# A decay mixer in 64x64 tiles, level by level over all blocks, with a stationary router, an early scatter and a combine by token tile

## The chip, the cores and the metric

One core of a Trainium2 chip. The metric is the device time of one execution in microseconds (us). Before the change it is 2587.63 us, the median of three runs (2585.57 to 2589.95).

## What is computed

Two layers of a streaming encoder over 544 tokens (512 of a prompt, 32 of a sample), model width 1024, in f32. Each layer normalises its input, projects it into three parallel token mixers with gates (A: latent attention; B: RWKV-7 time mixing; C: a convolution), adds them, and then sends each token through two of 16 experts. The change lies in mixer B and in the routing. Mixer B is, for each of 4 heads with a 64x64 state:

```python
def step(S, inp):
    r_t, w_t, k_t, v_t, kk_t, a_t = inp
    sa = jnp.einsum('bhij,bhj->bhi', S, -kk_t)
    S = (S * w_t[:, :, None, :] + sa[..., None] * (kk_t * a_t)[:, :, None, :]
         + v_t[..., None] * k_t[:, :, None, :])
    return S, jnp.einsum('bhij,bhj->bhi', S, r_t)
```

Routing takes the best of 4 groups and the best 2 of its 4 experts per token; each expert is `silu(h @ gate) * (h @ up) @ down` of inner width 256, weighted and summed into the token.

## The kernel before

The kernel is written in raw form: each engine has its own instruction list, engines meet at semaphores, and each list runs in the order of the code. Activations lie transposed in SBUF (`xT`, `hT`: 128 features x 8 tiles x 544 tokens). Weights for the projections come as 108 units of 512 KB per layer through a ring of six, on SP's queue. TensorE writes into the eight banks of PSUM, `PS[:, bank, :]`. In a loop over two layers the stages follow one another: modulation, convolution, mixer B, attention, merge, routing, a barrier of all engines with a branch on `fits`, and the experts.

**Mixer B** (`rwkv_pe`, `rwkv_act`, `rwkv_pool`, `rwkv_dve`). The recurrence is done in chunks of 64 tokens. Tokens are padded to 640 and cut into five blocks `p` of 128, two chunks each. VectorE prepares the scaled operands `kf`, `bf` and `ar` (L756 to L776); `ar` holds each operand twice, once for each half of the partitions (a head has 64 rows), with zeros in the other half, so that a full 128-row matmul gives one head. GpSimd clears it at L687. Then, for each block alone:

- TensorE transposes values and keys to token layout (L477 to L481) and forms the Gram products of 128x128 (L489, L492). VectorE masks them to the two diagonal 64x64 chunks and to the strict or full triangle (L790) and starts the inverse of a unit triangular matrix (`xx`) and its transpose (`xt`) (L796 to L801).
- Five levels double the size of the inverted diagonal blocks: L503 multiplies the masked matrix `mo` by `xx` into bank 7, ScalarE copies it to `tm` (L654), L517 and L521 multiply by `xt`, VectorE adds into `xx` and `xt` (L817, L821). Between L503 and L517 TensorE works one unit of the modulation (`ada_unit`, L368, sixteen records). VectorE also masks the next level's matrix (L806).
- With the inverse: L532 (`news`), ScalarE's copy L661, L539, L664, then the linear maps of the state (L545 to L567), which VectorE and ScalarE evict (L827 to L835, L668).

After all blocks the state goes through the nine chunks in a chain: two matmuls (L578) and two VectorE updates (L843) per chunk. Then outputs (L587), a sum (L850), and a group norm (L856 on).

**Routing** (`route_pe`, `route_act`, `route_pool`, `route_dve`). When all of `hT` is there (bias by ScalarE, L342 and L344), TensorE forms 20 router logits per token with `hT` as the stationary operand: five token tiles by eight slices (L1473). It then transposes `hT` to token layout in ten halves (L1490), which ScalarE copies to `htok` (L1503). VectorE picks group and experts in small dependent steps (L1521 to L1554, `both` marks the pairs), TensorE ranks the pairs (L1486), and VectorE computes the weights of the combine, then a slot per pair (L1573) and `fits`, whether no expert has over 128 tokens (L1582). After the barrier the sparse branch runs (`sparse_pool`, `sparse_sp`, `sparse_pe`, `sparse_act`, `sparse_dve`): GpSimd scatters the tokens to DRAM with ten indirect DMAs (L1726), and SP waits for all of them before it loads expert 0's tokens. TensorE transposes them (L1758), and so on for 16 experts (L1770, L1782, L1796). At the end GpSimd gathers the results by ten indirect DMAs (L1734). ScalarE waits for all ten and scales one half (L1850); VectorE makes the weighted sums of all five tiles (L1889), TensorE transposes them (L1807), VectorE updates `xT` with 40 operations (L1895).

## Time and profile before

| what | value |
|---|---|
| median of the runs | 2587.63 us |
| the profiled execution: its own time | 2586.04 us |
| its span, first to last instruction | 2584.2 us |
| TensorE busy, matmul | 2100.9 us, 81% |
| TensorE busy, weight load | 1582.7 us, 61% |
| VectorE busy | 879.5 us, 34% |
| ScalarE busy | 447.8 us, 17% |
| GpSimd busy | 138.9 us, 5% |
| mean granted TensorE clock | 0.879 |
| HBM traffic | 114 GB/s over the span |

All times and rows below come from that one profiled execution. A matmul of f32 appears as two records, each with a weight load (PEld) of its own; matmuls are pipelined, so the duration of a group `xN` is the time from the start of its first to the end of its last. "idle before <- X" is how long the engine stood still ahead of the group and what it waited for. The granted clock is a share of 2.4 GHz; 0.50 is the lower of its two levels. L numbers are lines of the kernel before.

### The profile page before, as it was taken

Reading aid. Unit: us, or ns where it says so; the run is one execution under the profiler, and the core shown is the slowest. Engines: PE = TensorE matmul, PEld = TensorE weight load, DVE = VectorE, ACT = ScalarE, POOL = GpSimd, SP = SyncE. Lnnn points to the kernel's source line nnn. Section 1 sums busy time; section 2 is a strip of 40 time slices with the busy share of each in tenths; the row PEclk is TensorE's granted clock in tenths of the full one; section 3 lists DMA queues with packets and bytes.
Section 4 is the critical chain, followed back from the end, with each engine's and each line's share of the span. In section 5 each row is a group of like instructions: output and inputs, shape, how many; then the busy total and the mean of one; then the engine's idle time right before and its main releaser. Section 6 shows DMA issues by size and latency. Waiting matters only on the chain. (4 is left out here: it accounts for less than half of the span.)

```text
span 2584.2 us, 29580 instructions
## 1 busy us (share of the span) xinstructions
PE 2100.9 (81%) x12121; PEld 1582.7 (61%) x12121; DVE 879.5 (34%) x1621; ACT 447.8 (17%) x978; POOL 138.9 (5%) x112
## 2 busy tenths in 40 slices
PE   4987888796799994989379778878878999858883
PEld 3765776545699983444158567765457999734431
DVE  1556444214322332111217554542233233321113
ACT  1112110012321221111110211100132212211111
POOL 0010000301000001000100100011100000010001
PEclk9987998897799995999679789988888999869996
DMA  6351111200022223688345311111001222238862
GB/s 252 128 200 34 50 50 35 72 26 1 9 82 82 82 94 123 255 311 321 127 172 205 115 38 62 58 37 46 26 1 32 84 82 80 100 126 323 315 247 104
DMA packets 67401, 296.44 MB, mean 115 GB/s; under 512 B 12208, under 2 KB 13296, under 8 KB 58416
## 3 DMA queue, kind: packets, MB, share of 16 engines
q1 hardware_dynamic: 52480, 255.67, 27.8%
q10 hardware_dynamic: 9776, 20.86, 2.1%
q0 software_dynamic: 4992, 17.83, 1.9%
q8 instruction: 102, 1.67, 0.3%
q14 instruction: 51, 0.42, 0.1%
HBM read 247.97 MB, written 46.35 MB: 114 GB/s over the span
## 5 line engine op out<-in xcount | busy, mean ns | idle before, releaser
L359 PE MATMUL PS<-s_hT,s_ring 128*128 128x272 f32 x1088 | 261.3, 404 | 25.0 <-issue 15.6
L359 PEld LDWEIGHTS PS<-s_hT,s_ring 128*128 128x128 f32 x1088 | 213.3, 197 | 71.2 <-issue 16.1
L1770 PE MATMUL PS<-s_arena 128*128 128x512 f32 x512 | 233.7, 611 | 17.7 <-DMA s_arena<-moe_gu 15.1
L1294 PE MATMUL PS<-s_x_hi,s_w_hi 128*128 128x272 f32 x1024 | 217.7, 294 | 11.7 <-ACT s_w_hi L1272 6.6
L1294 PE MATMUL PS<-s_x_hi,s_w_lo 128*128 128x272 f32 x1024 | 214.0, 291 | 0.0
L1294 PE MATMUL PS<-s_x_lo,s_w_hi 128*128 128x272 f32 x1024 | 213.6, 291 | 0.0
L1770 PEld LDWEIGHTS PS<-s_arena 128*128 128x128 f32 x512 | 97.2, 195 | 135.0 <-issue 132.3
L1281 DVE TENSOR_TENSOR s_w_lo<-s_ring,s_w_hi 128x1024 fp32r<-128x1024 f32 x64 | 78.4, 1225 | 294.6 <-ACT s_w_hi L1272 294.6
L1294 PEld LDWEIGHTS PS<-s_x_hi,s_w_hi 128*128 128x128 f32 x1024 | 164.4, 191 | 13.8 <-issue 6.8
L1294 PEld LDWEIGHTS PS<-s_x_lo,s_w_hi 128*128 128x128 f32 x1024 | 163.6, 192 | 0.0
L1294 PEld LDWEIGHTS PS<-s_x_hi,s_w_lo 128*128 128x128 f32 x1024 | 162.0, 191 | 0.0
L368 PE MATMUL PS<-s_ring,s_silu_c 128*32 128x128 f32 x1536 | 81.1, 358 | 52.3 <-DMA s_ring<-wstream 51.5
L1326 PE MATMUL PS<-s_arena,s_ring 128*128 128x272 f32 x512 | 119.9, 392 | 0.0
L1796 PE MATMUL PS<-s_arena 128*128 128x512 f32 x256 | 115.4, 594 | 2.9 <-ACT s_arena L1836 2.9
L1326 PEld LDWEIGHTS PS<-s_arena,s_ring 128*128 128x128 f32 x512 | 96.3, 190 | 18.8
L1870 DVE SCALAR_TENSOR_TENSOR s_arena<-s_arena,PS 128x256 f32<-128x256 f32 x32 | 13.5, 421 | 249.1 <-ACT s_arena L1826 249.1
L368 PEld LDWEIGHTS PS<-s_ring,s_silu_c 128*32 128x32 f32 x1536 | 51.0, 140 | 73.0 <-DMA s_ring<-wstream 62.1
L311 POOL TENSOR_TENSOR s_rs<-s_rs_in,s_minus_half 128x5 f32<-128x5 f32 (+2 forms) x13 | 27.7, 2128 | 1204.3 <-DVE s_rs_in L303 1102.8
L1758 PE MATMUL PS<-s_cst,s_arena 128*128 128x128 f32 x256 | 36.3, 287 | 66.9 <-DMA s_arena<-xs_d 66.9
L503 PE MATMUL PS<-s_arena 128*128 128x128 f32 x400 | 63.3, 307 | 33.1 <-DVE s_arena L806 33.1
L2117 DVE SCALAR_TENSOR_TENSOR s_arena<-s_arena,s_prm 128x574 f32<-128x574 f32 x120 | 87.4, 805 | 0.0
L1354 ACT ACTIVATE s_arena<-PS 128x272 f32<-128x272 f32 x96 | 32.9, 395 | 313.9 <-PE PS L1294 313.9
(334 smaller groups left out, 2929.4 us busy)
## 6 DMA issues: line engine op xcount, KB each, us to landing
s_ring<-wstream SPq DMA_DIRECT2D x216, 512.0 KB, 3.6
s_arena<-moe_gu SPq DMA_DIRECT2D x32, 2048.0 KB, 12.2
s_arena<-moe_dn SPq DMA_DIRECT2D x32, 1024.0 KB, 5.8
xs_d<-s_arena SPq DMA_DIRECT2D x32, 512.0 KB, 6.7
s_arena<-xs_d SPq DMA_DIRECT2D x32, 512.0 KB, 7.8
ys_d<-s_arena ACTq DMA_DIRECT2D x32, 512.0 KB, 8.7
s_arena<-qup SPq DMA_DIRECT2D x2, 1152.0 KB, 4.9
s_xT<-x SPq DMA_DIRECT2D x1, 2176.0 KB, 8.4
```

Source lines behind the costliest of these rows:

```text
L311: nc.gpsimd.tensor_tensor(rs[:, 0:n], rs_in[:, 0:n], minus_half[:, 0:n], ALU.pow).then_inc(s["rs"], 1)
L359: ins = nc.tensor.matmul(PS[0:rows, 2 * pair + h, 0:HALF], w[:, k, :], hT[:, k, h * HALF:(h + 1) * HALF], start=(k == 0), stop=(k == DT - 1))
L368: ins = nc.tensor.matmul(PS[g:g + 32, bank, col:col + P], silu_c[:, k, :], w[:, k, :], start=(k < 4), stop=(k >= 4), skip_group_check=True)
L503: ins = nc.tensor.matmul(PS[:, 7, h * P:(h + 1) * P], mo[:, h, :], xx[:, h, :], start=True, stop=True)
L1281: nc.vector.tensor_tensor(w_lo[:, j % 2], w, w_hi[:, j % 2], ALU.subtract).then_inc(g_["w_lo"], 1)
L1294: ins = nc.tensor.matmul(PS[:, 2 * pair + h, 0:HALF], w[:, j % 2, k, :], v[:, k, h * HALF:(h + 1) * HALF], start=(k == 0 and n == 0), stop ...
L1326: ins = nc.tensor.matmul(PS[:, 2 * (n % 4) + h, 0:HALF], w[:, k, :], branch(j - 3, k)[:, h * HALF:(h + 1) * HALF], start=(k == lo), stop=( ...
L1354: nc.scalar.activation(th[t % 2][:, b, h * HALF:(h + 1) * HALF], PS[:, 2 * (n % 4) + h, 0:HALF], ACT.Tanh, scale=0.5).then_inc(g_["th"], 1)
L1758: ins = nc.tensor.transpose(PS[:, k // 4, (k % 4) * P:(k % 4 + 1) * P], xe[e % 2][:, k * P:(k + 1) * P], ident)
L1770: ins = nc.tensor.matmul(PS[:, 2 + e % 2, :], xeT[e % 2][:, k, :], gu_w[e % 2][:, k, :], start=(k == 0), stop=(k == DT - 1))
L1796: ins = nc.tensor.matmul(PS[:, 5 + h, :], pactT[e % 2][:, k, :], dn_w[e % 2][:, k, 512 * h:512 * h + 512], start=(k == 0), stop=(k == 1))
L2117: ins = nc.vector.scalar_tensor_tensor(cy[:, t, :], cb[:, t, k:k + CYW], tap, cy[:, t, :], ALU.mult, ALU.add)
```

## The change

In mixer B every product becomes products of 64x64 tiles: operands are addressed by half of the partitions (in the Gram products `half(g)` of the input picks the head and `half(e)` of the output the chunk; in the levels both are `half(e)`), so the zeros and the second copy in `ar` go, and `gr`, `xx`, `tm`, `mo`, `et`, `zp` and `st` hold 64-wide tiles. All five blocks go through a level before the next level starts. The masks `mo` and the start of `xt` move from VectorE to GpSimd. The twenty units of the modulation are placed between the steps of a level, with a turn and a wait for `mod_ready` in each. After the levels the blocks' linear parts are interleaved (`news(p)`, `linear(p - 1)`, `tokens(p + 1)`, `solved(p)`). In the state chain each pair of heads has its own semaphore step, and the outputs of a chunk follow its state at once.

In routing the router's weights are the stationary operand (32 columns, padded), four column groups by `k % 4`, a matmul as soon as a slice of `hT` is biased; a small matmul with `pick20` sums the groups and turns the logits to token layout. Slots are computed ahead of the combine's weights, at a stride of 544 rows per expert, and GpSimd scatters in `route_pool`, ahead of the barrier. Row numbers for the gather are computed after the branch. In the combine ScalarE waits for the two gathers of a token tile instead of for all ten. The core of the diff (the dense branch and all layouts of buffers are left out):

```diff
+                for j, src in ((0, bf), (1, kf)):
+                    for t in range(2):
+                        for e in range(2):
+                            for g in range(2):
+                                o = 256 * j + 128 * t
+                                ins = nc.tensor.matmul(PS[half(e), b + g, o:o + 128].rearrange("p (k n) -> p k n", k=2),
+                                                       src[half(g), t, chunk(p, e)], ar[half(g), t, :, chunk(p, e)],
+                                                       start=True, stop=True)
+                ins.then_inc(q["gram"], 1)
...
+                for t in range(2):
+                    for e in range(2):
+                        for g in range(2):
+                            ins = nc.tensor.matmul(PS[half(e), 4 + b + g, 64 * t:64 * t + 64],
+                                                   ar[half(g), t, 0, chunk(p, e)], bf[half(g), t, chunk(p, e)],
+                                                   start=True, stop=True)
+                ins.then_inc(q["gram"], 1)
...
+            def level_t(lv, p):
+                pe.wait_ge(q["mo"], masked(lv, p))
+                if lv:
+                    pe.wait_ge(q["xe"], level_step(lv - 1, p))
+                else:
+                    pe.wait_ge(q["gm"], TT)
+                    pe.wait_ge(q["x0"], p + 1)
+                if p >= 2:
+                    pe.wait_ge(q["te"], level_step(lv, p - 2))
+                for m in range(4):
+                    for e in range(2):
+                        ins = nc.tensor.matmul(PS[half(e), p % 2, 64 * m:64 * m + 64],
+                                               mo[half(e), p, lv % 2, 64 * m:64 * m + 64],
+                                               xx[half(e), p, 0, 64 * m:64 * m + 64], start=True, stop=True)
+                ins.then_inc(q["t"], 1)
+
+            def level_x(lv, p):
+                pe.wait_ge(q["te"], level_step(lv, p))
+                if lv == 0:
+                    pe.wait_ge(q["x0"], TT)
+                for side in range(2):
+                    if side == 0 and lv == 4:
+                        continue
+                    for m in range(4):
+                        for e in range(2):
+                            xt_m = xx[half(e), p, 1, 64 * m:64 * m + 64]
+                            tm_m = tm[half(e), p % 4, 64 * m:64 * m + 64]
+                            o = 256 * side + 64 * m
+                            ins = nc.tensor.matmul(PS[half(e), 2 + p, o:o + 64], tm_m if side else xt_m,
+                                                   xt_m if side else tm_m, start=True, stop=True)
+                ins.then_inc(q["x"], 1)
...
+            for lv in range(5):
+                level_t(lv, 0)
+                level_t(lv, 1)
+                if lv:
+                    ada_group_turn(lv - 1)
+                level_t(lv, 2)
+                level_x(lv, 0)
+                level_t(lv, 3)
+                level_x(lv, 1)
+                if lv:
+                    pe.wait_ge(mod_ready, 2 + lv)
+                ada_unit(U_AD3 + 4 * lv, 7, 0)
+                level_t(lv, 4)
+                ada_unit(U_AD3 + 4 * lv + 1, 7, P)
+                level_x(lv, 2)
+                ada_unit(U_AD3 + 4 * lv + 2, 7, 2 * P)
+                level_x(lv, 3)
+                ada_unit(U_AD3 + 4 * lv + 3, 7, 3 * P)
+                level_x(lv, 4)
+            ada_group_turn(4)
...
+            def news(p):
+                pe.wait_ge(q["tpe"], 4 * p + 1)
+                if p:
+                    pe.wait_ge(q["nve"], p)
+                else:
+                    pe.wait_ge(q["xe"], level_step(4, 0))
+                for h in range(4):
                     for e in range(2):
-                        ins = nc.tensor.matmul(PS[:, 1, (2 + t) * P:(3 + t) * P], ar[:, t, e, co], ident,
-                                               start=(e == 0), stop=(e == 1))
-                ins.then_inc(q["tp"], 1)
-
+                        ins = nc.tensor.matmul(PS[half(e), 2, 64 * h:64 * h + 64], g_(p, e, 1, h, 0), tok_h(p, 0, e, h),
+                                               start=True, stop=True)
+                ins.then_inc(q["nv"], 1)
+
+            def solved(p):
+                pe.wait_ge(q["nve"], p + 1)
+                pe.wait_ge(q["tpe"], 4 * p + 4)
+                pe.wait_ge(q["xe"], level_step(4, max(p, 1)))
...
+            def linear(p):
+                pe.wait_ge(q["wue"], 2 * p + 1)
+                if p:
+                    pe.wait_ge(q["line"], 3 * p)
+                else:
+                    pe.wait_ge(q["xe"], TT * 5)
+                w = lambda e, a, h: wn[half(e), p % 2, a, h, :]
...
-                                               start=False, stop=True)
+                        for g in range(2):
+                            h = 2 * t + g
+                            nc.tensor.matmul(PS[half(g), 4 + e, 64 * t:64 * t + 64], w(e, 0, h), tok_h(p, 1, e, h),
+                                             start=True, stop=True)
...
+            tokens(0)
+            for p in range(TT):
+                news(p)
+                if p:
+                    linear(p - 1)
+                if p + 1 < TT:
+                    tokens(p + 1)
+                solved(p)
+            linear(TT - 1)
...
+            def outputs(c):
                 p, e = c // 2, c % 2
                 for t in range(2):
-                    for r in range(2):
-                        ins = nc.tensor.matmul(PS[64 * e:64 * e + 64, p, t * P:(t + 1) * P],
-                                               ar[:, t, 2 + r, c * 64:(c + 1) * 64], st[:, c if c < 8 else 9, t, :],
-                                               start=(r == 0), stop=(r == 1))
+                    for g in range(2):
+                        b, o = (g, (2 * p + t) * 64) if c < 8 else (2 + g, 64 * t)
+                        ins = nc.tensor.matmul(PS[half(e), b, o:o + 64], ar[half(g), t, 1, chunk(p, e)],
+                                               st[half(g), c if c < 8 else 9, t, :], start=True, stop=True)
                 ins.then_inc(q["y_mm"], 1)
+
+            for n in range(9):
+                c = (n - 1) % 9
+                for t in range(2):
+                    if n:
+                        pe.wait_ge(q["st"], 2 * (n - 1) + t + 1)
+                    for g in range(2):
+                        ins = nc.tensor.matmul(PS[half(g), 6 + t, 0:64], et[half(g), c // 2, c % 2, t, :],
+                                               st[half(g), c if c < 8 else 9, t, :], start=True, stop=True)
+                    ins.then_inc(q["st_mm"], 1)
+                outputs(n - 1 if n else 8)
...
+            for lv in range(5):
+                for p in range(TT):
+                    act.wait_ge(q["t"], level_step(lv, p))
+                    if p == 4:
+                        act.wait_ge(q["x"], level_step(lv, 0))
+                    elif lv:
+                        act.wait_ge(q["x"], level_step(lv - 1, p or 4))
+                    nc.scalar.copy(tm[:, p % 4, :], PS[:, p % 2, 0:256]).then_inc(q["te"], 1)
...
+            for p in range(TT):
+                pool.wait_ge(q["gm"], p + 1)
+                ch.link(nc.gpsimd.tensor_tensor(two(xx[:, p, 1, :]), strict(p), each4(c_("first_t")), ALU.mult))
+                nc.gpsimd.tensor_tensor(two(xx[:, p, 1, :]), two(xx[:, p, 1, :]), each4(ident64), ALU.add)\
+                    .then_inc(q["mo"], 1)
+                nc.gpsimd.tensor_tensor(two(mo[:, p, 0, :]), strict(p), each4(c_("levels")[:, 0:64]), ALU.mult)\
+                    .then_inc(q["mo"], 1)
+            for lv in range(1, 5):
+                for p in range(TT):
+                    if lv >= 2:
+                        pool.wait_ge(q["t"], level_step(lv - 2, p))
+                    nc.gpsimd.tensor_tensor(two(mo[:, p, lv % 2, :]), strict(p),
+                                            each4(c_("levels")[:, 64 * lv:64 * lv + 64]), ALU.mult).then_inc(q["mo"], 1)
...
+                nc.vector.tensor_tensor(gr[:, p, :, :, :, :, :].rearrange("p g j t k n -> p (g j t) (k n)"),
+                                        PS[:, b:b + 2, :].rearrange("p g (a n) -> p (g a) n", n=128),
+                                        c_("gram").unsqueeze(1).to_broadcast([P, 8, 128]), ALU.mult)\
+                    .then_inc(q["gm"], 1)
...
+                    nc.vector.tensor_tensor(xx[:, p, o:2, :].rearrange("p a n -> p (a n)"),
+                                            xx[:, p, o:2, :].rearrange("p a n -> p (a n)"),
+                                            PS[:, 2 + p, 256 * o:512], ALU.add).then_inc(q["xe"], 1)
...
+            for k in range(DT):
+                pe.wait_ge(nm["n1"]["out"], 2 * DT + 2 * k + 2)
+                g = 32 * (k % 4)
+                for h in range(2):
+                    ins = nc.tensor.matmul(PS[g:g + 32, 1 + h, 0:HALF], router_w[:, k, :],
+                                           hT[:, k, h * HALF:(h + 1) * HALF], start=(k < 4), stop=(k >= 4),
+                                           skip_group_check=True)
+            ins.then_inc(late["parts"][0], 1)
+            for n in range(4):
+                if n == 2:
+                    late_wait(pe, "parts_out", 2)
+                    for i in range(TT):
+                        m = P if i < 4 else TS
+                        ins = nc.tensor.matmul(PS[0:m, 0, 20 * i:20 * i + 20], lgT[:, i * P:i * P + m], c_("pick20"),
+                                               start=True, stop=True)
+                    ins.then_inc(e_["logit"], 1)
+                turn_token(n)
+            for n in range(4, 2 * TT):
+                pe.wait_ge(e_["hte"], n - 3)
                 if n == 8:
...
+            late_wait(act, "parts", 1)
+            nc.scalar.copy(lgT[:, 0:HALF], PS[:, 1, 0:HALF]).then_inc(late["parts_out"][0], 1)
...
+            pool.wait_ge(e_["hte"], 2 * TT)
+            late_wait(pool, "slots", 1)
+            for i in range(TT):
+                m = P if i < 4 else TS
+                for j in range(2):
+                    nc.gpsimd.indirect_dma_start(d["xs_d"], bass.IndirectOffsetOnAxis(ap=slot_i[0:m, j, i:i + 1], axis=0),
+                                                 htok[0:m, i, :], None).then_inc(s_scat, 16)
...
+            dve.wait_ge(e_["rank"], 1)
+            ch.link(V.tensor_tensor(pos[:, 0:4, :], PS[:, 1, 0:64].rearrange("p (i n) -> p i n", i=4),
+                                    c_("slot0").unsqueeze(1).to_broadcast([P, 4, NE]), ALU.add))
+            ch.link(V.tensor_tensor(pos[:, 4, :], PS[:, 1, 64:80], c_("slot0"), ALU.add))
+            for j in range(2):
+                ch.link(V.tensor_tensor(both_f[:, :, :], flat16(j), pos[:, :, :], ALU.mult))
+                ch.link(V.tensor_reduce(slot[:, j, :], both_f[:, :, :], AX_X, ALU.add))
+            V.tensor_copy(slot_i[:, :, :], slot[:, :, :]).then_inc(late["slots"][0], 1)
...
-            act.wait_ge(s_gath, t0 + 160)
             for i in range(TT):
                 m = P if i < 4 else TS
+                act.wait_ge(s_gath[i], t0 + 32)
...
+            ch.link(V.tensor_tensor(pos[:, :, :], pos[:, :, :], c_("row0").unsqueeze(1).to_broadcast([P, TT, NE]),
+                                    ALU.add))
+            for j in range(2):
+                ch.link(V.tensor_tensor(flat16(j), flat16(j), pos[:, :, :], ALU.mult))
+                ch.link(V.tensor_reduce(slot[:, j, :], flat16(j), AX_X, ALU.add))
+            V.tensor_copy(row_i[:, :, :], slot[:, :, :]).then_inc(p_s["rows"], 1)
```

## Rows read from the trace of the kernel before

**Rows 1.** Windows: start:end, width, busy PE, PEld, DVE, ACT, POOL, granted clock, DMA, GB/s.

```profile
222.00:423.00 201.00, 172.14 (x1370) 144.22 (x1370) 92.03 (x145) 34.80 (x75) 1.51 (x5) 0.92 0.17 54
985.00:994.00 9.00, 9.00 (x55) 8.91 (x55) 0.27 (x2) 0.00 (x0) 0.00 (x0) 0.50 0.00 0
```

**Rows 2.** Timeline of one level of one block: start, duration, instruction, idle before it.

```profile
242.99 1.13 PE L503 MATMUL PS<-s_arena 128*128 128x128 f32 x8
...
244.05 0.64 PE L368 MATMUL PS<-s_ring,s_silu_c 128*32 128x128 f32 x16
244.16 0.58 ACT L654 COPY s_arena<-PS 128x512 f32<-128x512 f32 x1 [3.25 <-PE PS L503]
...
245.79 1.06 PE L521 MATMUL PS<-s_arena 128*128 128x128 f32 x8
245.99 0.69 DVE L817 TENSOR_TENSOR s_arena<-s_arena,PS 128x512 f32<-128x512 f32 x1 [1.14 <-PE PS L517]
...
246.83 1.13 PE L503 MATMUL PS<-s_arena 128*128 128x128 f32 x8
```

**Rows 3.** Line 521: duration in ns min/median/max of all its instructions.

```profile
L521 PE MATMUL PS<-s_arena x400: 274/275/422, 237.8 to 1684.6; 128*128 128x128 f32 x134
```

**Rows 4.** Timeline ahead of the mixer, VectorE and TensorE.

```profile
210.66 2.60 DVE L759 TENSOR_TENSOR s_arena<-s_arena 64x1088 f32<-64x1088 f32 x2
...
221.92 0.47 PE L477 MATMUL PS<-s_cst,s_arena 128*128 128x128 f32 x1 [6.26 <-DVE s_arena L779]
```

**Rows 5.** Timeline of the end of the last block and of the state chain.

```profile
412.56 1.08 PE L532 MATMUL PS<-s_arena 128*128 128x64 f32 x8
...
418.80 0.66 PE L561 MATMUL PS<-s_arena 128*64 128x128 f32 x8
419.38 0.30 PEld L565 LDWEIGHTS PS<-s_arena 128*128 128x128 f32 x2 [0.17 <-issue]
...
421.42 0.37 ACT L668 COPY s_arena<-PS 128x256 f32<-128x256 f32 x1 [5.52 <-PE PS L567]
...
432.36 0.61 DVE L843 SCALAR_TENSOR_TENSOR s_arena<-PS,s_pend,s_arena 128x128 f32<-128x128 f32 x2 [1.32 <-PE PS L578]
...
438.88 5.68 PE L587 MATMUL PS<-s_arena 128*64 128x128 f32 x72
...
445.05 1.49 DVE L856 TENSOR_REDUCE s_rs_in<-s_arena 128x20 f32<-128x1280 f32 x1
```

**Rows 6.** Timeline of routing and scatter.

```profile
978.88 14.81 PE L1473 MATMUL PS<-s_router_w,s_hT 128*128 128x20 f32 x80 [7.73 <-ACT s_hT L344]
...
993.63 5.17 PE L1490 MATMUL PS<-s_cst,s_hT 128*128 128x128 f32 x32
...
999.30 0.24 DVE L1554 TENSOR_TENSOR s_both<-s_sel 128x80 bf16<-128x80 f32 x1
...
1002.64 0.17 DVE L1573 CAST s_slot_i<-s_slot 128x10 uint32<-128x10 f32 x1
...
1004.59 0.14 DVE L1582 CAST s_fits<-s_most 1x1 int32<-1x1 f32 x1
1008.17 1.22 POOL L1726 DMA_INDIRECT xs_d<-s_arena,s_slot_i  x1 [38.95 <-issue]
...
1019.67 0.86 POOL L1726 DMA_INDIRECT xs_d<-s_arena,s_slot_i  x1 [0.30 <-issue]
...
1026.71 1.35 PEld L1758 LDWEIGHTS PS<-s_cst,s_arena 128*128 128x128 f32 x7 [22.94 <-DMA s_arena<-xs_d]
```

**Rows 7.** Timeline of the gather and the combine.

```profile
1255.70 0.86 POOL L1734 DMA_INDIRECT s_arena<-ys_d,s_slot_i  x1 [0.30 <-issue]
1261.64 5.31 ACT L1850 ACTIVATE s_arena<-s_arena 128x1024 f32<-128x1024 f32 x5 [20.70 <-DMA s_arena<-ys_d,s_slot_i]
...
1268.81 9.76 DVE L1895 SCALAR_TENSOR_TENSOR s_xT<-PS,s_half_gt,s_xT 128x128 f32<-128x128 f32 x40
```

**Rows 8.** Groups of GpSimd's instructions.

```profile
L1141 POOL TENSOR_TENSOR s_arena<-s_arena,s_cst 32x544 f32<-32x544 f32 x2 | 2.6, 1322 | 56.9 <-PE PS L943 56.9
```

507 lines of the change are left out of this document (229 added, 278 removed).

## The prediction, made before the change was built

> **What bounds the kernel now.** The windows by stage come first. In the mixer of one layer (222 to 423 us) TensorE is recorded busy for 172 of 201 us, yet only 54 GB/s move and the granted clock is 0.92 [rows 1], the upper level nearly all the time. Neither memory nor the clock is the limit there. The timeline of one level shows what is: TensorE's eight records (L503), ScalarE's copy (L654), sixteen more records (L517, L521), VectorE's adds (L817, L821), and only then the next level's L503, 3.84 us after the last one [rows 2]. One block of 128 tokens is in flight, so whatever is busy is a link of one chain. The products are 128x128 while only their two diagonal 64x64 tiles are wanted. A matmul of f32 is two records; eight records of L521 take 1.06 us, of which the last takes 0.275 [rows 2, 3], so one record is paced at (1.06 - 0.275) / 7 = 0.112 us. The mixer proper runs from 221.92 (first transpose, [rows 4]) to 445.05 us (first reduction over the finished output, [rows 5]): 223.1 us. The second layer repeats it within half a microsecond, and one layer stands for both here.
>
> The second serial stretch is routing: TensorE holds 80 router records for 14.81 us, VectorE's small steps follow until the slots are known at 1002.8, `fits` at 1004.73, the engines' barrier and branch, ten scatters one behind the other on GpSimd, and the first expert matmul at 1026.71 [rows 6]. The third is the combine, where ScalarE starts only when the last of ten gathers has landed [rows 7].
>
> **The mixer, step by step.** The new kernel cuts every product into 64x64 tiles and walks level by level over all five blocks, so that a block's copy and add lie beside the other blocks' matmuls. I count records of TensorE per layer: Gram products 48 per block, 240; levels 5 x (80 + 160) less 80, as the last level has one side, 1120; the rest of a block (news, solved, linear) 128, 640; states and outputs 16 for each of nine chunks, 144. Together 2144.
>
> What one such record costs no row shows. Bounds: a weight of 128 columns with only 64 moving columns still has 8 records in 1.08 us, 0.115 each (L532, [rows 5]), so the load of the weight sets the pace there, not the moving side. L561, with 64 weight columns and its output halves in turn, has 8 records in 0.66 us, (0.66 - 0.27) / 7 = 0.056 [rows 5]. L368, 32 columns in four column tiles, has 16 in 0.64, 0.025 [rows 2]. The low bound is 0.028, half of L561, if weights of the two row halves also load at once; it lies just above L368, the fastest pace here. The high one is 0.112, if a small tile costs what a full one does. I take 0.056: L561 is the nearest shape and its pace is half of L521's, as its weight columns are.
>
> Work before: the two pairs of half-partition VectorE operations (L759 and L775, four of 1.3 us) become two over 128 partitions, and TensorE waits for that chain [rows 4]. Gain 2.6.
>
> Gram: 48 x 0.056 = 2.7 us a block on TensorE. VectorE has one mask over 1024 columns (est. 1.25, twice L817's 0.69 less its fixed part) and two operations over 256 (0.4 each), 2.1 us, beside it. 5 x 2.7 plus a last mask of 1.2: 14.7. GpSimd does three products of 256 columns per block; L1141 takes 1322 ns for 544 [rows 8], so est. 0.7 each, 2.1 a block, and later one mask per block and level, 3.5 us per level. Both are hidden; without that cover a level would be as long as GpSimd's five masks only above 3 us each.
>
> Levels: 1120 x 0.056 = 62.7. Twenty units of the modulation ride along at 16 x 0.025 = 0.4 (8.0), their turns are 40 records at 0.11 (4.4). The array changes its tile shape about ten times a level; L565, the first full-size load behind L561, stands behind a gap of 0.17 [rows 5], 50 x 0.17 = 8.5. Sum 83.6. ScalarE per level: five copies of 256 columns (0.37, [rows 5]) and one of 512 (0.58), 2.4 us; VectorE five adds, 3.4 us; both hidden in 17. The added waits for `mod_ready` are for one 0.17 us operation issued a matmul group earlier: nothing. The modulation's weights need 4 x 512 KB in 17 us, 123 GB/s, above today's 54 but with an idle DMA share; nothing.
>
> The change works its tile shapes against one rule: the Trainium skill (TensorEngine Tiling, Key Properties) says that changing the tiling mode drains TensorE. By that rule, the trace agrees: the 0.17 gap is that drain as far as a row shows it. A drain of a whole matmul's 0.275 would add 5 us a layer.
>
> Rest of a block: linear 96 x 0.056 = 5.4, transposes 8 x 0.11 = 0.9, then a stretch of 2.5 until the evicted solution allows the next linear (ScalarE's value and token copies, four to five at 0.37, then 0.6, while TensorE does solved and news, 1.8). That is 8.8; four of them 35.2, the first block 5.6 without a linear, the last linear 6.2: 47.0. States: now a step is 1.93 us, VectorE's 0.61 and its wait of 1.32 [rows 5]. The new one has 16 records (0.9) and a wait of 0.2; nine are 9.9, start 0.5, four sums for y 2.2: 12.6.
>
> Mixer 14.7 + 83.6 + 47.0 + 12.6 = 157.9. Gain 223.1 - 157.9 + 2.6 = 67.8 a layer.
>
> **Routing.** Weights stationary: four records of 272 columns for each slice of hT as it arrives. The engine sat idle for 7.73 us before L1473 [rows 6], so most lie there, but at half clock; the last slice's pair ends between 980.6 (column tiles overlap) and 987.4 (they don't). I take 981. Then an eviction in two halves (0.6), ten records of the gathering matmul at L1473's 0.184 (1.9) behind two token halves: logits at 984 instead of 993.7. VectorE's chain is the same up to `both` (999.54 before), so 989.8, rank 0.6, slots 1.8: 992.2. ScalarE's last copy of tokens ends there too. GpSimd issues the ten scatters ahead of the barrier: first to last were 11.5 + 0.86 us [rows 6], so to 1004.7. The barrier waits for them; `fits` is ready at 996, hidden. From the end of `fits` to the first scatter were 1008.17 - 1004.73 = 3.4; SP's first load of tokens goes at 1008.1 and, by the 3.4 from that issue to the first expert matmul, L1758 starts at 1011.6. Gain 15.1; 9 if the tiles don't overlap, 16 at best. Queued behind GpSimd's wait is nothing but the scatters, and behind SP's nothing new. The experts' own row numbers are five VectorE steps while the first tokens are in flight: hidden.
>
> **Combine.** Gathers stay as they are. ScalarE and VectorE scale tile i when it lands, but VectorE's 40 updates of x (9.76 us) still stand behind its fifth sum. After the last landing at 1261.64 there remain one pass of 1.06 and one of est. 1.2, so 1263.9 instead of 1268.81 [rows 7]. Gain 4.9. Other edits (slots at a stride of 544 rows, smaller constants, memsets, semaphores) move the same bytes or less off the path: nothing.
>
> **Sum.** 67.8 + 15.1 + 4.9 = 87.8 a layer, 175.6 for two. The profiled execution took 2586.0 us (span 2584.2), 1.6 under the median of 2587.6; 2586.0 - 175.6 = 2410.4.
>
> **Rivals.** A, the forecast: 0.056 at the upper clock, chance 0.42, its own range 2375 to 2450.
>
> B, the two row halves load and multiply at once: 0.028. Gram is then VectorE's 12.2, levels 31.4 + 20.9 = 52.3, blocks 6.1 x 4 + 8.6 = 33, states 9: 106.5, gain 119 + 20 = 139 a layer, 2308. For it: L368's 0.025 shows four column tiles overlapping. Against: no row has two row halves in turn. Chance 0.27. This is the time that the Trainium skill's rule would give (TensorEngine Tiling, Key Properties: different tiles can load and multiply in parallel); the trace bears it out for column tiles only.
>
> C, the clock falls to its lower level (1.2 GHz) for a good part of the tile stages, with tiles overlapping in part: between 985 and 994 TensorE is busy for 9.00 of 9.00 us with full weights and 20 moving columns, and is granted 0.50 [rows 1]. Short moving sides could do that in the mixer too. At 0.056 held by the lower clock plus slower modulation, turns and transposes (+14 a layer) 2438; half of the records at 0.09 (+36) and half of the 14, 2497. Chance 0.20, 2430 to 2520.
>
> D, slower than before: the lower clock all through the mixer and tiles one at a time, 64 columns twice at 1.2 GHz, 0.107 a record. +0.051 x 2144 = 109 and the same 14: mixer 281, 55.6 over today's 225.7, of which routing and combine give back 20: 2657. It decides from 0.090 a record (2144 x 0.034 = 74, the forecast's gain of 88 less the 14). For it: the same 0.50 row, and L1473's 0.184 a record. Against: 0.92 over today's mixer, gaps included, and L561's 0.056. Chance 0.07.
>
> The remaining 0.04: gains from records near 0.08, or a draw within 0.2% of today where they are at 0.09.
>
> **Numbers.** Range 2300 to 2480: all of A and B and the near part of C. About 0.2% (5 us) is what a measurement of this kernel can tell from none. Faster 0.91, same 0.02, slower 0.07.
>
> **What would show it.** Right: records of the tile matmuls starting 0.056 apart within a group, a granted clock above 0.9 in the levels, levels 17 us apart, the mixer from about 219 to 377 us, first expert matmul 33 us after the last slice of hT instead of 48, updates of x 2.3 us after the last gather. Paces of 0.03 mean B, a row of 0.5 with a busy TensorE C or D. I am wrong altogether if the levels wait for VectorE, ScalarE or GpSimd, or if GpSimd's scatters are slower beside the other engines' work than the 1.26 us apart they have now.

## The result, and the profile after

The changed kernel takes 2297.06 us (median of 4 runs, 2292.27 to 2304.59) against 2588.79 us before on the same chip: ratio 0.8876, interval 0.8849 to 0.8903. The forecast was 2410 with a range from 2300, so the change is better than the forecast by 113 us and lies just under the range. It is near where rival B was (2308). The profiled execution took 2292.27 us (span 2290.5), to be set against 2586.0.

Windows of the changed kernel (start:end, width, busy PE, PEld, DVE, ACT, POOL, granted clock, DMA share, GB/s): the Gram products, the levels, the rest of the blocks, the state chain.

```profile
219.00:231.50 12.50, 8.83 (x240) 8.34 (x241) 10.18 (x14) 0.00 (x0) 8.70 (x12) 0.77 0.01 3
231.50:287.00 55.50, 54.72 (x1482) 48.80 (x1483) 17.55 (x32) 12.24 (x30) 16.86 (x26) 0.97 0.54 177
287.00:313.00 26.00, 23.00 (x680) 20.82 (x678) 5.58 (x16) 11.86 (x35) 0.31 (x1) 1.00 0.12 40
313.00:321.50 8.50, 8.03 (x151) 6.83 (x152) 5.94 (x22) 0.00 (x0) 0.00 (x0) 1.00 0.02 5
```

The mixer lasts from 219.03 to 321.56 us, 102.5 us where it was 223.1. TensorE is busy for 54.72 of 55.50 us of the levels: the serial chain of [rows 2] is gone, and the clock stays at its upper level (2.4 GHz) nearly throughout. The second half of one level, and the start of the next at 276.85 (timeline: start, duration, instruction, idle before it):

```profile
270.81 0.65 PE L368 MATMUL PS<-s_ring,s_silu_c 128*32 128x128 f32 x16
270.93 0.69 DVE L930 TENSOR_TENSOR s_arena<-s_arena,PS 128x512 f32<-128x512 f32 x1 [0.71 <-PE PS L534]
271.38 0.68 PE L517 MATMUL PS<-s_arena 64*64 64x64 f32 x16
271.99 0.64 PE L368 MATMUL PS<-s_ring,s_silu_c 128*32 128x128 f32 x16
272.11 0.37 ACT L735 COPY s_arena<-PS 128x256 f32<-128x256 f32 x1 [1.75 <-PE PS L517]
272.57 1.15 PE L534 MATMUL PS<-s_arena 64*64 64x64 f32 x32
...
276.85 1.10 PE L517 MATMUL PS<-s_arena 64*64 64x64 f32 x32
```

L517 has 32 records in 1.10 us, of which the last lasts 0.22 to 0.27: one record of a pair of diagonal tiles costs (1.10 - 0.25) / 31 = 0.027 us, half of the 0.056 in the forecast. Levels start 11.0 to 11.9 us apart, not 17. ScalarE's copy and VectorE's add lie beside it. One of the later blocks:

```profile
296.26 0.64 ACT L768 ACTIVATE s_arena<-PS 128x512 f32<-128x512 f32 x1
...
296.95 0.46 PE L621 MATMUL PS<-s_arena 64*64 64x64 f32 x16 [0.31 <-ACT s_arena L768]
...
297.46 0.65 PE L634 MATMUL PS<-s_arena 64*64 64x64 f32 x32
...
301.86 0.46 PE L621 MATMUL PS<-s_arena 64*64 64x64 f32 x16 [0.31 <-ACT s_arena L768]
```

A block takes 4.91 us, with one wait of 0.31. L634's 32 records need 0.65 us, about 0.013 each: here all four tiles of the array take turns. After the last block comes the state chain, 0.72 us for two sides of a chunk where a step took 1.93 before [rows 5], up to the first reduction:

```profile
318.65 0.48 DVE L949 SCALAR_TENSOR_TENSOR s_arena<-PS,s_pend,s_arena 128x64 f32<-128x64 f32 x2 [0.24 <-PE PS L677]
319.37 0.48 DVE L949 SCALAR_TENSOR_TENSOR s_arena<-PS,s_pend,s_arena 128x64 f32<-128x64 f32 x2 [0.24 <-PE PS L677]
...
321.56 1.49 DVE L966 TENSOR_REDUCE s_rs_in<-s_arena 128x20 f32<-128x1280 f32 x1
```

Routing, the timeline that answers to [rows 6]:

```profile
848.75 6.88 PE L1600 MATMUL PS<-s_hT,s_router_w 128*32 128x272 f32 x32 [1.97 <-ACT s_hT L344]
...
854.16 0.31 ACT L344 ACTIVATE s_hT<-s_hT,s_mod 128x32 f32<-128x32 f32 x1
...
857.66 0.24 DVE L1664 TENSOR_TENSOR s_arena<-PS,s_router_b 128x80 f32<-128x80 f32 x1 [1.56 <-PE PS L1609]
...
865.77 0.17 DVE L1705 CAST s_slot_i<-s_slot 128x10 uint32<-128x10 f32 x1
866.83 1.22 POOL L1650 DMA_INDIRECT xs_d<-s_arena,s_slot_i  x1 [21.86 <-ACT s_arena L1637]
...
878.30 0.85 POOL L1650 DMA_INDIRECT xs_d<-s_arena,s_slot_i  x1 [0.30 <-issue]
884.96 0.82 SPq L1878 DMA_DIRECT2D s_arena<-xs_d  x2
888.56 1.75 PE L1893 MATMUL PS<-s_cst,s_arena 128*128 128x128 f32 x7 [19.89 <-DMA s_arena<-xs_d]
```

From the last slice of hT (854.47) to the first expert matmul are 34.1 us; there were 47.9. The end of the combine, for [rows 7]: the updates now start 6.2 us after the last gather is issued (1120.0), not 12.3.

```profile
1118.31 1.71 POOL L1869 DMA_INDIRECT s_arena<-ys_d,s_row_i  x1 [0.30 <-issue]
...
1122.62 2.19 ACT L1985 ACTIVATE s_arena<-s_arena 128x1024 f32<-128x1024 f32 x2 [1.95 <-DMA s_arena<-ys_d,s_row_i]
1123.80 2.47 DVE L2031 SCALAR_TENSOR_TENSOR s_arena<-s_arena 128x1024 f32<-128x1024 f32 x2 [1.82 <-ACT s_arena L1985]
1126.20 9.76 DVE L2037 SCALAR_TENSOR_TENSOR s_xT<-PS,s_half_gt,s_xT 128x128 f32<-128x128 f32 x40
```

So the 293.7 us between the two profiled executions are, for layers one and two: mixer 120.6 and 121.8, ahead of it 2.9 and 7.0, routing 13.8 and 13.8, combine 6.1 and 4.5, all else 3.2 together. Of the 7.0 some is chance: in the twelve other profiles of this study the code ahead of the first mixer, the same in all of them, took 217.8 to 224.7 us. Effects of a few us are therefore read below from their own stage.

### The profile page after: what moved, and what is told of

Same layout as the page of the kernel before. It is cut to its first block and busy times, and to the rows that moved or that the text cites. A ratio compares the mean times of both kernels' runs of the same rounds, so it can differ in the third digit from the quotient of the medians.

```text
span 2290.5 us, 33582 instructions
## 1 busy us (share of the span) xinstructions
PE 1885.5 (82%) x14177; PEld 1402.7 (61%) x14177; DVE 758.0 (33%) x1459; ACT 428.4 (19%) x960; POOL 180.2 (8%) x178
## 3 DMA queue, kind: packets, MB, share of 16 engines
q8 instruction: 118, 1.93, 0.3%
## 5 line engine op out<-in xcount | busy, mean ns | idle before, releaser
L1905 PE MATMUL PS<-s_arena 128*128 128x512 f32 x512 | 232.3, 607 | 14.9 <-DMA s_arena<-moe_gu 12.3
L1404 PEld LDWEIGHTS PS<-s_x_hi,s_w_hi 128*128 128x128 f32 x1024 | 164.6, 191 | 13.8 <-issue 6.8
L368 PE MATMUL PS<-s_ring,s_silu_c 128*32 128x128 f32 x1536 | 76.5, 343 | 53.1 <-DMA s_ring<-wstream 52.9
L368 PEld LDWEIGHTS PS<-s_ring,s_silu_c 128*32 128x32 f32 x1536 | 49.2, 135 | 69.5 <-DMA s_ring<-wstream 62.1
L1893 PEld LDWEIGHTS PS<-s_cst,s_arena 128*128 128x128 f32 x256 | 29.3, 146 | 86.7 <-DMA s_arena<-xs_d 83.7
## 6 DMA issues: line engine op xcount, KB each, us to landing
s_arena<-moe_gu SPq DMA_DIRECT2D x32, 2048.0 KB, 12.3
```

The source lines that it names most:

```text
L368: ins = nc.tensor.matmul(PS[g:g + 32, bank, col:col + P], silu_c[:, k, :], w[:, k, :], start=(k < 4), stop=(k >= 4), skip_group_check=True)
L1404: ins = nc.tensor.matmul(PS[:, 2 * pair + h, 0:HALF], w[:, j % 2, k, :], v[:, k, h * HALF:(h + 1) * HALF], start=(k == 0 and n == 0), stop ...
L1893: ins = nc.tensor.transpose(PS[:, k // 4, (k % 4) * P:(k % 4 + 1) * P], xe[e % 2][:, k * P:(k + 1) * P], ident)
L1905: ins = nc.tensor.matmul(PS[:, 2 + e % 2, :], xeT[e % 2][:, k, :], gu_w[e % 2][:, k, :], start=(k == 0), stop=(k == DT - 1))
```

## The experiments

All start from the changed kernel unless said otherwise.

**What one record costs.** Behind the last level of each layer:

```diff
+pe.wait_ge(q["xe"], 5 * TT)
+def probe(r, c, m, n=64):
+    o = 64 * (m % 4)
+    return (PS[half(c), 4 + r, o:o + n], xx[half(r), m % 5, 1, o:o + 64], xx[half(r), m % 5, 0, 0:n])
+for m in range(16):
+    nc.tensor.matmul(PS[:, 6, 0:P], xx[:, m % 5, 1, 0:P], xx[:, m % 5, 0, 0:P], start=True, stop=True)
+for m in range(16):
+    nc.tensor.matmul(*probe(0, 0, m), start=True, stop=True)
...
```

The following five loops are (0, m % 2), (m % 2, 0), (m % 2, m % 2), (m % 2, (m // 2) % 2) and (m % 2, m % 2) with n = 128 as row half and column half.

> Seven groups of 16 extra products (32 records of TensorE each) stand behind the levels, their results are read by nobody. Theory, tiles side by side: a record of f32 holds its own tile for the time of its moving columns, 0.112 us for 128 and 0.056 for 64, and records for other tiles run meanwhile. Then the pace is 0.112 for full 128x128 products, 0.056 for one 64x64 tile again and again, 0.028 for two tiles in turn whether they differ in columns, in rows or in both, 0.014 for four tiles in turn, and 0.056 for two diagonal tiles with 128 moving columns. Rival 1, price by size: every 64x64 record takes 0.028 of the whole engine, also one tile again and again and four in turn. Rival 2, only column halves overlap (what the forecast's 0.056 rested on): rows in turn 0.056, columns in turn 0.028. The whole program gains 32 x (0.112 + 0.056 + 3 x 0.028 + 0.014 + 0.056) = 10.3 us a layer and some gaps, so about 24 us over the changed kernel's 2297, 2321, under the theory; under rival 1 about 20.

The timeline of TensorE there (every group has 32 records; one or two at a border are shown apart and left out here):

```profile
286.03 3.82 PE L571 MATMUL PS<-s_arena 128*128 128x128 f32 x32
289.78 2.02 PE L573 MATMUL PS<-s_arena 64*64 64x64 f32 x31
291.58 0.27 PE L575 MATMUL PS<-s_arena 64*64 64x64 f32 x1
...
292.51 0.27 PE L577 MATMUL PS<-s_arena 64*64 64x64 f32 x1
...
293.45 0.27 PE L579 MATMUL PS<-s_arena 64*64 64x64 f32 x1
...
294.38 0.28 PE L581 MATMUL PS<-s_arena 64*64 64x64 f32 x3
...
294.49 0.63 PE L581 MATMUL PS<-s_arena 64*64 64x64 f32 x29
294.91 1.96 PE L583 MATMUL PS<-s_arena 64*64 64x128 f32 x32
```

From start to start over 32, or over the records shown: one tile alone (L573) 1.80, 0.056 each; columns in turn (L575), rows in turn (L577) and diagonal (L579) 0.93, 0.94 and 0.93, 0.029 each; four tiles (L581) (0.63 - 0.22) / 28 = 0.015; full products (3.82 - 0.27) / 31 = 0.115; two tiles with 128 moving columns (1.96 - 0.27) / 31 = 0.055. Every number is the theory's within 0.003: both rivals fall. A tile is held for the length of the moving side, and the halves overlap in rows as well as in columns. The whole took 2322.4 us (one run). This is what the Trainium skill states (TensorEngine Tiling (Array Packing), Key Properties: different tiles can load and multiply in parallel); by that rule, the trace agrees, now for rows too.

**Tiles in turn.** The same products, the one tile's four ahead of the other's (in `level_t` and `level_x`):

```diff
-for m in range(4):
-    for e in range(2):
+for e in range(2):
+    for m in range(4):
```

> In the levels the eight records of one diagonal tile stand together, then the eight of the other, instead of taking turns; nothing else differs. Theory, tiles side by side: a pair of records in turn costs 0.056, so 1120 records a layer go from 0.028 to near 0.056 each, +31 a layer: levels 55 to about 86 us, the whole 2297 + 60 = 2357. Rival, price by size: the order does not matter, levels 55, whole 2297 (within 5).

Measured 2323.2 us (ratio 0.8969, 0.8951 to 0.8986). The levels take 66.0 us, 10.7 more, a third of what the theory gave and not the rival's nothing. The timeline shows why it is less:

```profile
239.69 1.54 PE L534 MATMUL PS<-s_arena 64*64 64x64 f32 x32
...
249.20 0.22 PE L517 MATMUL PS<-s_arena 64*64 64x64 f32 x1
249.21 0.22 PE L534 MATMUL PS<-s_arena 64*64 64x64 f32 x1
```

32 records need 1.54 us, 0.041 each, between 0.029 and 0.056. Where the tile changes, records of the one and of the other start side by side: the next tile's first record starts beside the fifth of the eight before it, so that only a part of each run of one tile is serial. The 0.056 expected for runs of eight was wrong; the order matters all the same.

**The forecast's price, made true.** Each level product issued twice:

```diff
-for e in range(2):
+for e in (0, 1, 0, 1):
```

> Every product of the levels is issued twice over (tiles in turn, same operands, same place), so that a useful record costs what the forecast took for it, 0.056 us instead of 0.028. Theory: the forecast's sum for the levels was sound but for that price; 1120 more records a layer at 0.028 are +31, levels from 54.6 to 55.3 now to about 86 (the forecast had 83.6), the whole 2297 + 63 = 2360. Rival: the levels have other slack (waits on ScalarE, VectorE and GpSimd that the extra records fill), so that less than the 31 shows; or code comes too slowly for twice the records and more shows, above 90.

Levels 88.4 us, 33.8 more than the 54.6 of the changed kernel measured once more (below), which is 0.030 for each of the 1120 added records; 2372.6 us in all (ratio 0.9171, 0.9117 to 0.9225). At this price the forecast's sum for the levels gave 83.6, so its other terms (units, turns, changes of shape) were near.

**Block after block.** `level_step` becomes 5 * p + lv + 1, all four engines walk the levels of one block before the next, and a unit of the modulation stands between the two products of a level:

```diff
-for lv in range(5):
-    for p in range(TT):
+for p in range(TT):
+    for lv in range(5):
```

> The 64x64 tiles stay, but the levels are walked block after block again, with the modulation's units in the time of ScalarE's copy. Theory: one level is then a chain of 16 records (0.65), copy (0.37), 32 records (1.10), VectorE's add (0.69) and four handovers of 0.1 to 0.2, 3.3 to 3.8 us; 25 of them are 82 to 95 us instead of 55, the whole 2297 + 55 to 80 = 2352 to 2377. So of the 120 us that a layer's mixer gained, 30 to 40 are the interleaving. Rival: smaller tiles alone carry the gain, since TensorE fills its time anyway: levels below 62, whole below 2312.

Measured 2345.1 us (ratio 0.9053, 0.9033 to 0.9073). One level in the timeline:

```profile
242.72 0.68 PE L515 MATMUL PS<-s_arena 64*64 64x64 f32 x16 [0.88 <-DVE s_arena L915]
243.33 0.65 PE L368 MATMUL PS<-s_ring,s_silu_c 128*32 128x128 f32 x16
243.44 0.37 ACT L720 COPY s_arena<-PS 128x256 f32<-128x256 f32 x1 [2.85 <-PE PS L515]
243.90 1.15 PE L532 MATMUL PS<-s_arena 64*64 64x64 f32 x32
245.10 0.69 DVE L915 TENSOR_TENSOR s_arena<-s_arena,PS 128x512 f32<-128x512 f32 x1 [2.53 <-PE PS L532]
245.93 0.68 PE L515 MATMUL PS<-s_arena 64*64 64x64 f32 x16 [0.88 <-DVE s_arena L915]
```

3.2 us a level where full tiles took 3.84 [rows 2]: the levels are 79.2 us (81.5 in the second layer), just under the 82 to 95 expected, and the mixer is 126.5 in the first layer. That is 23.9 over the interleaved levels beside 55.3 (27.1 in the second layer), so interleaving is worth 24 of the 120.6 us that the first layer's mixer gained. What smaller tiles save in the same serial order needs the levels before. In the first block they run from here to here:

```profile
232.91 2.08 PE L503 MATMUL PS<-s_arena 128*128 128x128 f32 x8 [3.31 <-DVE s_arena L806]
...
254.27 1.08 PE L532 MATMUL PS<-s_arena 128*128 128x64 f32 x8
```

The five blocks take 21.4, 20.4, 21.5, 20.4 and 20.4 us, 103.9 together. That is more than 25 x 3.84, as the first level of a block stood behind a pause of TensorE and had the lower clock for a part (6.3 us at a granted 0.53 in the first block, 5.2 at 0.67 in the second). Smaller tiles in serial order, with the rest of the change in place, thus save 24.7 us in the levels (22.4 in the second layer), a part of it by the clock, which was 0.94 over the levels here and 0.86 over those of the first block before. The other 72 of the 120.6 come from all around the levels (Gram products, masks, transposes, linear maps, states), which in this kernel are done for all blocks together or pipelined, on small tiles; no run here separates these.

**Fewer changes of tile shape.** The four units of a level together:

```diff
-if lv:
-    pe.wait_ge(mod_ready, 2 + lv)
-ada_unit(U_AD3 + 4 * lv, 7, 0)
 level_t(lv, 4)
-ada_unit(U_AD3 + 4 * lv + 1, 7, P)
 level_x(lv, 2)
-ada_unit(U_AD3 + 4 * lv + 2, 7, 2 * P)
 level_x(lv, 3)
-ada_unit(U_AD3 + 4 * lv + 3, 7, 3 * P)
+if lv:
+    pe.wait_ge(mod_ready, 2 + lv)
+for j in range(4):
+    ada_unit(U_AD3 + 4 * lv + j, 7, j * P)
 level_x(lv, 4)
```

> The four units of the modulation of a level stand together ahead of the last block's second products instead of in four places: two changes of tile shape for them instead of eight. Theory, each change is a stop of about 0.17 to 0.2 us that nothing covers: 30 fewer a layer, levels 55 to 50, the whole 2297 - 10 = 2287, ratio to the kernel before 0.884. Rival: the units cover the way through ScalarE and VectorE, and without them TensorE waits as long: no change, ratio 0.8876, or up to 5 us more.

Slower: 2310.1 us (ratio 0.891, 0.8892 to 0.8928; the changed kernel measured once more, below, had 0.8845 to 0.8885), levels 56.9 and 58.2 us. Neither theory had it. TensorE has four stops a layer inside one line, with no wait. The timeline, at the end of the first one:

```profile
254.15 1.61 PE L534 MATMUL PS<-s_arena 64*64 64x64 f32 x48 [1.98 <-issue]
```

The windows ahead of it and over it (columns as above; the last but one is the DMA share):

```profile
246.00:248.00 2.00, 2.00 (x53) 1.93 (x48) 0.69 (x1) 0.75 (x2) 1.06 (x2) 1.00 0.93 320
248.00:250.00 2.00, 2.00 (x63) 1.98 (x64) 0.28 (x2) 0.37 (x1) 1.09 (x2) 1.00 0.99 248
250.00:252.00 2.00, 2.00 (x76) 2.00 (x70) 1.26 (x2) 0.62 (x2) 0.94 (x2) 1.00 0.85 330
252.00:254.00 2.00, 0.17 (x6) 0.03 (x2) 0.00 (x0) 0.13 (x1) 0.53 (x1) 1.00 0.06 23
```

The stops of the first layer add up to 6.6 us; without them the levels would be the 50 of the theory. Each stands behind a burst: the end of four units releases four ring slots at once, the DMA share goes to 0.85 to 0.99 for 6 us, and then TensorE stands still for 2.2 us while next to nothing moves. A packet of 16 KB on a DMA queue for instructions starts at 251.78, 0.2 us ahead of the stop, the first since 243.81. The changed kernel has one such stop, 0.9 us ahead of 254.27 in its first layer. The next experiment takes the burst away and nothing else, by waits on SP:

```diff
 sp.wait_ge(unit_done, n - RING + 1)
+lv, k = divmod(n - U_AD3 - RING, 4)
+if 0 <= lv < 4 and k:
+    sp.wait_ge(q["te" if k == 1 else "xe"], level_step(lv + 1, (0, 2, 1, 2)[k]))
```

> The four units of the modulation together as in units_together, but of the four ring loads (512 KB each) that their end releases, three wait for steps of the next level, so that they go out some 2 us apart. Theory: units_together had four to five stops of 1.5 to 2.2 us a layer in the levels, in which no engine was waited for, each behind 4 to 6 us of a DMA share of 0.85 to 0.99; TensorE's instructions come by DMA as well and stood behind that burst. With the loads spaced the stops go, and the levels fall to 50 to 51 us (56.9 in units_together, 55.3 in the changed kernel): 10 us less than the changed kernel in all, ratio 0.884. Rival: TensorE takes in instructions faster than they come, whatever else moves, since the small records follow each other without the slower units between; then the stops stay and the levels stay at 56 to 58.

The stops shrink to 2.4 and 1.8 us a layer and the levels to 53.0 and 52.2 us: 4 to 6 less than with the burst, 1.6 and 2.1 less than the changed kernel (54.6 and 54.3 beside it). The burst was the larger part of the cause; stops of 0.3 to 0.9 us stay. How the stops end says what TensorE lacks in them: in the levels of the thirteen profiles of the changed kernel and its variants there are 25 of 0.45 us or more inside one line and without a wait, and each ends 1.25 to 1.58 us after the end of a 16 KB instruction packet (in the stop above: packet 251.78 to 252.74, TensorE again at 254.15), although two such packets lie 4.5 to 7.5 us apart there. So TensorE is short of instructions in these stops. That the data loads hold the packets back fits the burst and its spacing, but is argued and not shown. The whole, 2298.7 us (0.8887, 0.8863 to 0.891), can't be told from the yardstick:

> The changed kernel once more, as the yardstick on the same chip for the three beside it: 2297, ratio 0.8876. In its levels TensorE has at most one stop of over 0.3 us that no wait explains.

2295.7 us, ratio 0.8865 (0.8845 to 0.8885), no unexplained stop above 0.31 us in the levels.

**Routing, undone in parts.** The router with hT stationary (and its 20 columns moving), without the copies and the gathering matmul:

```diff
-for k in range(DT):
-    pe.wait_ge(nm["n1"]["out"], 2 * DT + 2 * k + 2)
...
+pe.wait_ge(nm["n1"]["out"], 4 * DT)
+for i in range(TT):
+    m = P if i < 4 else TS
+    for k in range(DT):
+        ins = nc.tensor.matmul(PS[0:m, 0, 20 * i:20 * i + 20], hT[:, k, i * P:i * P + m],
+                               router_w[:, k, 0:20], start=(k == 0), stop=(k == DT - 1))
```

> The router's logits come out of products with hT as the stationary operand again, 80 records behind the last slice, and no copies and gathering matmul. Theory: logits are ready 14.9 us after the last slice as in the kernel before instead of 3.2 us, and nothing hides it: +11.7 a layer, 2297 + 23 = 2320, ratio 0.8965. Rival: the copies of the tokens and the scatters were the chain, so that only part of it shows: +5 a layer or less, 2307.

2331.3 us (0.9009, 0.8984 to 0.9033). The stage takes 47.3 and 46.6 us instead of 34.1 and 33.7, 13 a layer, nothing of it hidden:

```profile
858.08 14.81 PE L1600 MATMUL PS<-s_router_w,s_hT 128*128 128x20 f32 x80 [7.73 <-ACT s_hT L344]
```

It also shows how little the early scatters are worth beside the old router: 47.3 against 47.9 us before.

The scatters behind the branch (the ten indirect DMAs moved from `route_pool` to the head of `sparse_pool`):

```diff
 def sparse_pool(pool):
+    for i in range(TT):
+        m = P if i < 4 else TS
+        for j in range(2):
+            nc.gpsimd.indirect_dma_start(d["xs_d"], bass.IndirectOffsetOnAxis(ap=slot_i[0:m, j, i:i + 1], axis=0),
+                                         htok[0:m, i, :], None).then_inc(s_scat, 16)
```

> GpSimd's ten scatters stand behind the barrier and the branch again; the rest of the routing is the changed kernel's. Theory: fits is ready at 869.6, and by the kernel before it is 3.44 us from there to the first scatter and 18.54 us from the first scatter to the first expert matmul, 891.5 instead of 888.6; in the changed kernel the barrier stands behind the scatters and itself takes 5.5 us there, which would put it at 893.7. So +3 to +5 a layer, the whole 2303 to 2307, ratio 0.890 to 0.8915. The forecast had this part at about 10 us a layer. Rival: the barrier behind the scatters costs what the early start gave: no change.

2305.3 us (0.891, 0.8883 to 0.8937); the stage takes 36.8 and 36.2 us, 2.6 more, just under the 3 to 5 expected.

```profile
886.41 0.86 POOL L1866 DMA_INDIRECT xs_d<-s_arena,s_slot_i  x1 [0.30 <-issue]
...
890.17 0.82 SPq L1883 DMA_DIRECT2D s_arena<-xs_d  x2
```

Measured from the last slice of hT, the changed kernel's scatters start 5.6 us earlier than these (12.4 against 18.0), but the barrier is behind them: from the end of the last issue to SP's load are 5.8 us there (879.15 to 884.96) and 2.9 here (887.27 to 890.17).

**The combine.** ScalarE waits for all gathers first:

```diff
 for i in range(TT):
-    m = P if i < 4 else TS
     act.wait_ge(s_gath[i], t0 + 32)
+for i in range(TT):
+    m = P if i < 4 else TS
```

> The combine waits for all ten gathers again before ScalarE scales the first tile. Theory: after the last landing ScalarE then has five passes of 1.15 us instead of one, so that VectorE's last sum and the 9.76 us of updates behind it end 4 x 1.1 = 4.4 us later in each layer: 2297 + 9 = 2306, ratio to the kernel before 0.891. Rival: VectorE's own sums of 1.24 us are the chain (five of them behind the landing against one), then up to 5 us a layer, 2307; or the scaling was hidden anyway: no change.

2311.6 us (0.8938, 0.8913 to 0.8963); from the last issue to the last update are 21.7 and 21.6 us instead of 15.9 and 17.1, so 5.8 and 4.5 more where 4.4 was expected.

Then a version that might gain: VectorE's updates of a tile between the sums.

```diff
+weighted(0)
 for i in range(TT):
+    if i + 1 < TT:
+        weighted(i + 1)
     m, g = (P, 0) if i < 4 else (TS, 1)
     dve.wait_ge(p_s["yt"], i + 1)
```

> A version that might be faster than the changed kernel: VectorE updates x with tile i as soon as tile i + 1 is summed, instead of all 40 updates (9.76 us) behind the fifth sum. Theory: VectorE is idle between landings 2.5 us apart, which holds a sum of 1.24 and part of the 2.0 of a tile's updates; by that the last update ends about 4.4 us earlier in each layer, 2297 - 9 = 2288, ratio 0.884. Rival: TensorE's transposes of a tile come too late for that and VectorE waits between: no change.

12.4 us in both layers, 3.5 and 4.7 less. The whole, 2291.3 us (0.8862, 0.8833 to 0.889), can't be told from the changed kernel's, the stage can. VectorE is now the chain, sum and updates end to end:

```profile
1117.36 1.28 DVE L2031 SCALAR_TENSOR_TENSOR s_arena<-s_arena 128x1024 f32<-128x1024 f32 x1
1118.56 2.17 DVE L2041 SCALAR_TENSOR_TENSOR s_xT<-PS,s_half_gt,s_xT 128x128 f32<-128x128 f32 x8
...
1121.82 3.41 DVE L2041 SCALAR_TENSOR_TENSOR s_xT<-PS,s_half_gt,s_xT 128x128 f32<-128x128 f32 x16
```

Both gains in one kernel:

> units_spaced and sums_between in one kernel. Theory: they touch different stretches, so their gains add: levels 50 to 51 us, combine 12.4 us a layer instead of 16 to 17; 10 + 8 = 18 us under the changed kernel, 2279, ratio 0.881. Rival: the levels don't fall (see there), then the 8 us of the combine alone, 2289.

2287.4 us (0.8835, 0.8811 to 0.8859), 8.3 under the yardstick's median beside it, though the intervals still touch. Levels 53.7 and 52.9, with stops of up to 1.3 us that add up to 3.0 and 2.4; combine 13.7 and 12.4. It is the lowest median measured in the study.

## Why the prediction was wrong

The step that failed is the price of a tile record. I took L561's 0.056 "as the nearest shape" [rows 5], and kept 0.028 as the low bound for rival B. L561 has two column halves in turn with 128 moving columns. Its 0.056 was already an overlap: two tiles, 0.112 each. The new products move 64 columns, which halves it again. I had read the halving as a matter of the weight's columns, from L521 against L561, and took L532 (128 weight columns, 64 moving, 0.115) to mean that only the load counts. The rows that stood there, L368's four column tiles at 0.025 with 128 moving columns, fit 0.1 for each tile divided by four, and should have been given more weight; that row halves overlap too only the probe shows.

Per layer, in us (forecast, rival B, measured in the first layer):

| term | forecast | B | measured |
|---|---|---|---|
| work ahead, gain | 2.6 | 2.6 | 2.9 |
| Gram, 219.03 to 231.5 | 14.7 | 12.2 | 12.5 |
| levels, to 286.8 | 83.6 | 52.3 | 55.3 |
| rest of blocks, to 313.2 | 47.0 | 33 | 26.4 |
| states and y, to 321.56 | 12.6 | 9 | 8.4 |
| routing, gain | 15.1 | 15.1 | 13.8 |
| combine, gain | 4.9 | 4.9 | 6.1 (4.5) |

- **Levels.** 28.3 of the miss of 55.3 in the mixer. The price alone makes 31.4 (1120 x 0.028); the other terms came out 3.0 too low together (one stop of 0.9 is in that). The 0.17 for a change of shape was a little high: units_together has 30 changes fewer, and without its stops its levels would be 50.3 and 50.4, 4.3 and 3.9 us under the 54.6 and 54.3 of after_again, so 0.13 to 0.14 a change.
- **Rest of blocks.** 20.6 of the miss. The 96 records of the linear maps were put at 5.4 us and take 2.0, as four tiles take turns in 64 of them and two in the other 32, and the stretch of 2.5 that should have waited for ScalarE and the solution is 1.9 with a wait of 0.31. This is also where B was too dear.
- **Gram.** VectorE bounds it, as B had it (a period of 2.26 us a block). The 2.98 us that TensorE stands still ahead of the first level end 0.10 us after VectorE's fifth mask (L904, to 231.41), for which that level waits; the profile puts the wait down to GpSimd's L808, whose work had been done 0.66 us before. That TensorE would bound it at 2.7 was wrong with the price.
- **Clock** (rival C, D). 0.97 over the levels and 1.00 after them; only the Gram stretch, behind a pause of TensorE, has 0.77. The changed router was granted the lower level for part of its stretch, 0.73 over 848.7 to 855.7. Both rivals are excluded here.
- **Routing.** 1.3 of the 15.1 missed: the 3.4 us that I carried over for barrier and branch are 5.8 behind the scatters. Logits came 2 us earlier than put (3.2 us after the last slice), so the two errors partly cancel. Undone one by one, router and early scatter give 13.1 and 2.6, more than the 13.8 together, as the scatters are worth only 0.6 beside the old router. By the forecast's own numbers the early scatters were worth 6.4 (996 + 3.4 + 18.5 = 1018 behind the branch, 1011.6 ahead of it), not the 10 named in the expectation of late_scatter.
- **Combine.** Direction and mechanism held, and the wait for all gathers, put back, cost 5.8 and 4.5.
- **Beside it.** The modulation's weights moved at 177 GB/s over the levels without a wait, and the masks on GpSimd (0.7 to 0.8 each, 0.7 estimated) stayed off the path.

The range was too narrow at its lower end for its own list of cases: B at 2308 had a chance of 0.27 and no width below it, though its own terms were bounds taken from records with two tiles, and the four-tile products had none. That B came within 11 us is in part luck: its levels were 3.0 us a layer too short and its blocks 6.6 too long.

## What to carry to other kernels

Price a record of a small tile by its moving side (with 64 weight columns 0.056 us for 64 moving; for 128 two tiles in turn took 0.055 each, so 0.11), and divide by the number of tiles that take turns. No tile here has more weight columns than moving ones; where a full product had, 128 against 64 in L532, the record took 0.115 all the same [rows 5]. Then order the products so that neighbours lie in different tiles. When a chain through three engines is the limit, let several independent blocks share it: of the 49 us that the levels gained here (103.9 to 55.3), 25 came with the smaller tiles and 24 with the interleaving. A gain on an engine that is full can be eaten by a burst of loads that a bunched release of buffers sets off: look at the DMA share ahead of stops that wait for nothing, and at the instruction packets.

## What was not expected of the hardware

- In units_together TensorE stops without a wait for up to 2.7 us behind 4 to 6 us of DMA share near 1, and starts again 1.25 to 1.58 us after the end of an instruction packet; spacing three loads of 512 KB cut the stops from 6.6 to 2.4 us in the first layer.
- Runs of eight records on one tile still overlap with the next tile's at their ends: 0.041 a record instead of 0.056.
- Changes of tile shape cost 0.13 to 0.14 us each (3.9 to 4.3 us for 30), a little under the 0.17 of the one gap in the rows before. The Trainium skill (TensorEngine Tiling (Array Packing), Key Properties) says that a change of tiling mode drains TensorE; by that rule, the trace agrees.
- VectorE's add of the identity over 128x256 (L913), SBUF to SBUF while GpSimd works, takes 0.75 us, and L911, which reads PSUM, 0.41. The kernel before has the same kind of add over twice the columns, SBUF to SBUF with GpSimd idle (its L801), in 0.68. That points to GpSimd's work beside it; no run here takes that work away and leaves the rest.
